# Sums of squares moved ahead of two input tiles, a silu table loaded behind a root, and four squares summed directly on TensorE, in a hybrid decoder layer

## The diff under test

The two sums of squares of x1 on TensorE (`sum_x1`) move from the middle of slab 2 to a place in `up_first`, behind the products of slabs 0 and 1 with input tiles 0 to 5 and ahead of those with tiles 6 and 7. Behind the root ScalarE runs a silu on one column, so that the automatic load of its table stands there. The highs of slabs 4 to 7 (FIRST_UP + PLACES on) stand elsewhere: slab 4 behind the root, slab 5 behind the taps of f = 0, slabs 6 and 7 behind `ff_hi` of f = 0, where 4 and 5 stood behind the root, 6 behind the taps and 7 behind `ff_hi`. At the end GpSimd adds only the pairs (0, 1) and (2, 3), and TensorE sums squares 4, 5, 6 and 7 directly.

```diff
--- before.py
+++ after.py
@@ -1425,6 +1425,9 @@
         DOWN_AHEAD = [(), (1, 2)] + [(f + 1,) for f in range(2, F - 1)] + [()]
         LAST_PAIR = HEADS // 2 - 1
         LAST_GROUPS = [(c, 2) for c in range(0, C - 2, 2)] + [(C - 2, 1), (C - 1, 1)]
+        LAST_SUMS = [(c, "added", c // 2 + 1) for c in range(0, C // 2, 2)]
+        LAST_SUMS += [(c, "squared", C // 4 + 1) for c in range(C // 2, C - 2)]
+        LAST_SUMS += [(C - 2, "squared", C // 2), (C - 1, "squared", C // 2 + 1)]
         sum_ps = psum[:, 7, 0:Q]
         h_sum_ps = psum[:, 4, 0:Q]
 
@@ -1478,7 +1481,7 @@
             for f in range(F):
                 for half in range(2):
                     slabs.low(pool, KV_SLABS + FIRST_UP + PLACES + 2 * f + half)
-            for c in range(0, C - 2, 2):
+            for c in range(0, C // 2, 2):
 
                 pool.wait_ge(x2_squared, c // 2 + 1)
                 g.tensor_tensor(sq[:, c, 0:OWN], sq[:, c, 0:OWN], sq[:, c + 1, 0:OWN], ALU.add).then_inc(x2_added, 1)
@@ -1547,6 +1550,8 @@
                         end = up_tiles(n, part)
                         if part[0] > 0:
                             end.then_inc(raised, 1)
+                    if part[0] == 0:
+                        sum_x1()
 
             def up(f):
                 for half in range(2):
@@ -1556,10 +1561,7 @@
                         pe.wait_ge(ff_split, f - UP_BANKS // 2 + 1)
                     elif n >= UP_BANKS:
                         pe.wait_ge(ff_ready, f - UP_BANKS // 2 + 1)
-                    up_tiles(n, range(2))
-                    if n == 2:
-                        sum_x1()
-                    up_tiles(n, range(2, C)).then_inc(raised, 1)
+                    up_tiles(n, range(C)).then_inc(raised, 1)
 
             def down(f):
                 pe.wait_ge(dn_split, f + 1)
@@ -1590,11 +1592,8 @@
                 if f >= DOWN_LAG:
                     down(f - DOWN_LAG)
 
-            for c in (*range(0, C - 2, 2), C - 2, C - 1):
-                if c < C - 2:
-                    pe.wait_ge(x2_added, c // 2 + 1)
-                else:
-                    pe.wait_ge(x2_squared, C // 2 - 1 + c - (C - 3))
+            for c, done, count in LAST_SUMS:
+                pe.wait_ge(x2_added if done == "added" else x2_squared, count)
                 for t in range(OWN // P):
                     end = nc.tensor.matmul(o_sum_ps[:, t, :], sq[:, c, t * P:(t + 1) * P], ones[:, 0:2], start=c == 0,
                                            stop=c == C - 1)
@@ -1648,8 +1647,8 @@
             act.wait_ge(x1_summed, 1)
             nc.scalar.activation(rms_h[:, :], h_sum_ps, ACT.Sqrt, bias=k["eps"][:, :],
                                  scale=1.0 / D).then_inc(rms_h_ready, 1)
-            for n in range(PLACES, PLACES + 2):
-                slabs.high(act, KV_SLABS + FIRST_UP + n)
+            nc.scalar.activation(rms_o[:, 0:1], k["eps"][:, :], ACT.Silu)
+            slabs.high(act, KV_SLABS + FIRST_UP + PLACES)
             for f in range(F):
                 for half in range(2):
                     n = 2 * f + half
@@ -1659,7 +1658,7 @@
                     nc.scalar.activation(u_sb[:, n % 4, :], psum[:, n % UP_BANKS, HALO:Q], ACT.Copy,
                                          scale=w_conv[:, 2, F * half + f:F * half + f + 1]).then_inc(tap_ready, 1)
                 if f == 0:
-                    slabs.high(act, KV_SLABS + FIRST_UP + PLACES + 2)
+                    slabs.high(act, KV_SLABS + FIRST_UP + PLACES + 1)
                 act.wait_ge(convolved, 4 * f + 4)
                 nc.scalar.activation(psum[:, (2 * f + 1) % UP_BANKS, 0:OWN], u_sb[:, (2 * f + 1) % 4, :],
                                      ACT.Silu).then_inc(gated, 1)
@@ -1669,7 +1668,8 @@
                 nc.scalar.activation(ff_hi[:, f % 2, :], psum[:, 2 * f % UP_BANKS, 0:OWN],
                                      ACT.Copy).then_inc(ff_hi_ready, 1)
                 if f == 0:
-                    slabs.high(act, KV_SLABS + FIRST_UP + PLACES + 3)
+                    for n in (2, 3):
+                        slabs.high(act, KV_SLABS + FIRST_UP + PLACES + n)
                 for ahead in DOWN_AHEAD[f]:
                     down_high(ahead)
                 if f >= 1:
```

## The program it belongs to

```
x = x + mix @ w_o                              # x1 in the kernel
h = rmsnorm(x, g_ffn)
u = causal_dwconv(h @ w_up, w_ffn_conv)        # 3 taps; w_up is 1024 x 5632
a, g = u[..., :2816], u[..., 2816:]
x = x + (silu(g) * a) @ w_down                 # x2 in the kernel
return rmsnorm(x, g_final)                     # x * rsqrt(mean(x*x) + 1e-6) * g
```

## Where the time went without the edit

| what | value |
|---|---|
| median of 3 runs | 606.01 us (605.05 to 610.4) |
| the profiled execution | 604.63 us |
| span of its slowest core (core 1) | 602.8 us |
| spans of all cores | 596.3 to 602.8 us |
| TensorE busy on core 1 | 572.7 us, 95% |
| VectorE, ScalarE, GpSimd busy | 363.2, 307.6, 275.0 us |
| mean granted TensorE clock of core 1 | 0.977 |
| moved by DMA | 104.22 MB, 173 GB/s |

### One profiled run, no edit

How to read it: one execution, slowest core, us unless ns; L and a number is a source line. 1 busy time by engine, 2 the same in 40 slices (tenths; PEclk the granted TensorE clock), 3 DMA queues, 4 the chain that set the end, 5 groups by cost and what they waited for, 6 DMA issues and landing times. The chain is left out here.

```text
span 602.8 us, 10941 instructions; the slowest of 8 cores (596.3 to 602.8 us)
## 1 busy us (share of the span) xinstructions
PE 572.7 (95%) x4250; PEld 545.5 (90%) x4250; DVE 363.2 (60%) x589; ACT 307.6 (51%) x498; POOL 275.0 (46%) x169
## 2 busy tenths in 40 slices
PE   6999899999999987989999999998999999999995
PEld 5899799899998987988988988998999999999995
DVE  2565765565813655687798975676455545554553
ACT  5826145044132622168976787675545555555432
POOL 3841030030007877237564563776555655564402
PEclk9999999999999998899999999997999999999996
DMA  8576253533475798979889970884755545545001
GB/s 232 193 188 193 97 204 124 140 146 134 129 256 157 193 226 181 228 247 215 190 196 213 242 166 11 254 264 117 227 184 211 177 155 193 211 172 178 1 2 70
DMA packets 50443, 104.22 MB, mean 173 GB/s; under 512 B 5404, under 2 KB 25532, under 8 KB 50236
## 3 DMA queue, kind: packets, MB, share of 16 engines
q1 hardware_dynamic: 50104, 103.26, 59.0%
q10 hardware_dynamic: 288, 0.27, 0.1%
HBM read 84.32 MB, written 19.19 MB: 172 GB/s over the span
## 5 line engine op out<-in xcount | busy, mean ns | idle before, releaser
L201 POOL TENSOR_TENSOR w_lo<-w_raw,w_hi 128x1024 fp32r<-128x1024 f32 (+1 forms) x72 | 173.9, 2428 | 138.3 <-ACT w_hi L194 130.3
L194 ACT ACTIVATE w_hi<-w_raw 128x1024 fp32r<-128x1024 f32 (+1 forms) x72 | 75.4, 1058 | 59.3 <-PE psum L86 52.3
L84 PE MATMUL psum<-h_hi,w_hi 128*128 128x258 f32 x352 | 101.4, 288 | 2.8 <-DVE ff_lo L1764 2.8
L86 PE MATMUL psum<-h_hi,w_lo 128*128 128x258 f32 x352 | 100.8, 286 | 0.0
L85 PE MATMUL psum<-h_lo,w_hi 128*128 128x258 f32 x352 | 100.4, 285 | 0.0
L1035 POOL TENSOR_TENSOR p_lo<-p_sb,p_hi 128x516 fp32r<-128x516 f32 x37 | 49.6, 1345 | 52.0 <-ACT p_hi L1176 51.6
L84 PE MATMUL psum<-w_hi,x_hi 128*128 128x260 f32 x256 | 73.1, 285 | 0.0
L86 PE MATMUL psum<-w_hi,x_lo 128*128 128x260 f32 x256 | 72.3, 283 | 0.0
L85 PE MATMUL psum<-w_lo,x_hi 128*128 128x260 f32 x256 | 72.1, 282 | 0.0
L84 PEld LDWEIGHTS psum<-h_hi,w_hi 128*128 128x128 f32 x352 | 67.9, 193 | 3.0 <-issue 2.9
L85 PEld LDWEIGHTS psum<-h_lo,w_hi 128*128 128x128 f32 x352 | 68.1, 194 | 0.0
(11 more groups left out here) (196 smaller groups left out, 1539.9 us busy)
## 6 DMA issues: line engine op xcount, KB each, us to landing
w_raw<-in_w_up SPq DMA_DIRECT2D x44, 512.0 KB, 6.4
dn_raw<-in_w_down SPq DMA_DIRECT2D x22, 512.0 KB, 5.0
v_d<-v_st SPq DMA_DIRECT2D x16, 512.0 KB, 2.7
w_raw<-in_w_own SPq DMA_DIRECT2D x16, 512.0 KB, 7.2
v_h<-v_d SPq DMA_DIRECT2D x8, 1024.0 KB, 9.9
x_raw<-in_x_chunks SPq DMA_DIRECT2D x15, 512.0 KB, 7.2
k_hi_d<-k_hi SPq DMA_DIRECT2D x16, 256.0 KB, 2.6
k_lo_d<-k_lo SPq DMA_DIRECT2D x16, 256.0 KB, 3.3
```

What stands on the lines that cost most here:

```text
L84: nc.tensor.matmul(out, l_hi, r_hi, start=start and n == 0, stop=False)
L86: last = nc.tensor.matmul(out, l_lo, r_hi, start=False, stop=stop and n == len(parts) - 1)
L194: self.nc.scalar.activation(hi, raw, ACT.Copy).then_inc(self.hi_ready, 1)
L201: self.nc.gpsimd.tensor_tensor(lo, raw, hi.bitcast(F32), ALU.subtract).then_inc(self.split, 1)
```

## Expected

TensorE's stall before slab 4 and the low clock behind it were taken as the bound. Idle time 2.56 plus clock 1.60 to 2.75 less 0.2 gave 4.0 to 5.1; 4.7 off 606.01 made 601.3 us, range 599.0 to 604.5.

## Timing with the edit

The edit saved 0.76% of the run time.

The changed kernel takes 601.63 us (median of 8 runs, 599.93 to 603.83) and the kernel before 605.25 us (8 runs, 603.81 to 610.4). The ratio of the runs is 0.9924, 95% interval 0.9900 to 0.9949. Timed a second time, the ratio was 0.9941 (0.9914 to 0.9968). The ratios leave out executions in which cores of one die ran for long at a lower clock, and the medians hold all. So it is faster by some 0.6 to 0.8%, and that is clear of no change, though under 1%.

What follows compares the result with a forecast made beforehand.

Steps and rivals of the forecast that it cites:

- What bounds: TensorE before slab 4: 2.8 us wait for `ff_lo`, then 48 matmuls at low clock, costing 2.75 us (core 1), 1.60 (core 0).
- The sums: TensorE in `up`: sums moved ahead of inputs 6 and 7 start at 398.55, wait 0.29 us; root 1.87 us earlier.
- The table: ScalarE behind the root: load takes 1.28 us, no drain; one-column silu 0.2 us; ScalarE free at 401.6.
- Taps and release: First tap 402.6, convolution ends 404.8, TensorE released 406.69, ready 406.61; slab 4 starts 2.56 us earlier.
- The order of highs: ScalarE's highs 4 to 7 reordered: low parts still in time, costs nothing while a slack of 3 us stands.
- The transfers: Loads of slabs 10 and 11 on SP: costed at nothing; rival, 3%, they become the bound, 613.5 us at 22 us landing.
- The end: Final sums of squares: GpSimd adds two pairs, TensorE four more passes; 0.18 us later, taken as 0.2 us cost.
- The sum: Whole kernel: core 1 gains 2.56 + 2.75 less 0.2, 5.1 us; core 0 2.56 + 1.60 less 0.2, 4.0 us.
- The clock's part: 48 matmuls from slab 4 to `down`: full clock without the idle stretch gains 2.75 us on core 1, 1.60 on core 0.
- the first rival: Before slab 4: gap closes only in part, table switch takes 1.28 us more; gain 2.2 us, 603.8 us; chance 8%.
- the second falls: Slab 4 on: gap closes but clock falls anyway, for the short wait ahead of the sums; 603.6 us; chance 8%.
- nothing changes: Slab 4: something other than `ff_lo` releases it, leaving 0.3 us ahead of the sums and 0.2 at the end; 606.5 us; 4%.

Runs made afterwards that it cites:

- The filled stall: Kernel before plus six extra matmuls on TensorE ahead of slab 4's wait; first up to first down product 21.09 to 21.11 us on all 8 cores, no ratio.

## Review

### Why the prediction was right, and where it was off

**What bounds.** The idle time ahead of slab 4, and the low clock behind it, were the two things to gain, and both were gained. The filled stall shows that the second hangs on the first. The prediction had taken that from one window row and two cores.

**The sums.** Forecast: at 398.55 on core 1's scale, 4.60 us after the first product, with 0.29 us more of waiting. Measured: 4.51 us (399.80 less 395.29) and 0.2 us. The root was to come 5.67 us after it and came at 5.68.

**The table.** Forecast: 1.28 us directly behind the root, with no drain. Measured: the root ends at 401.45, the load runs from 401.47 to 402.75, the one-column silu starts at 402.76 and the high of slab 4 at 402.87. There is no room for a further 1.38 us, so the drain that the Trainium skill names (ScalarE: Activation LUTs, What ACT_TABLE_LOAD costs) is not in this trace, and the measurement decides.

**Taps and release.** Forecast: first tap 8.65 us after the first product, convolution at 10.85, TensorE released at 12.74 and ready at 12.66. Measured: 8.53, then 10.68 (405.97), `ff_lo` at 12.43, and slab 4 at 12.72 in its usual step. So even the 0.1 us that was left ahead of slab 4 was not waited for. The stretch was to be 18.5 us and is 18.50.

**The order of highs.** The prediction said that the new order costs nothing, and that held. The low parts of slabs 4 and 5 ended 11.1 and 13.5 us after the first product (forecast 11.05 and 13.45), and the second `ff` was split at 18.1, where slab 6 started at 21.4. What the new order gains it put in words only, without a figure. It is worth 0.88 us, as much as the table's 0.79. That the old order would have been held up by slab 2, once the sums were early, was not in the prediction.

**The transfers.** Forecast: issued at 413.9, 20.0 us after the first product (414.4 in its rival), landed with slack. The issue of slabs 10 and 11 came at 415.58, 20.3 us after it, and they had landed by 423.0 and 424.3, the first in 7.5 us where 6.4 was the median of the rows. On core 7's scale they were wanted by 427.8, so 3.5 us were left. The least was 2.9 us, on core 2.

**The end.** Forecast: 0.18 us later at full clock. Measured: 3.16 against 2.98 us. This part of the change is a small loss, and the changed kernel would be no worse without it.

**The size.** The term that was mis-sized is the clock's, in the last step from cores to the time. The sum gave 4.0 to 5.1 us, and 4.7 was taken because the slowest core was thought likely to be one that had lost most. The clock's part is 1.3 us in the mean, where the sum had 1.60 and 2.75: two cores of eight lost nothing, five lost 1.5 us and one 2.7. Which core is slowest is decided for the most part by the stages ahead, whose end differs by nearly 5 us between cores, and only in part by the clock. In the profiled execution before, it was the clock: core 1 was slowest, though core 2 reached `up` 0.6 us later. So the gain to expect is near the mean one, 3.7 us, or a little above it. That is argued and not tested. The medians moved by 3.6 us in the first timing (605.25 to 601.63) and by 3.2 in the second (606.19 to 602.95), and the ratios, 0.9924 and 0.9941, make it 4.6 and 3.6 us. Their intervals hold the forecast of 0.992 as well as 3.7 us, 0.994, so it is the cores that show the size, and not the time. That the forecast 601.3 us and the measured 601.63 are so close is luck in part: by the medians the gain was taken 1.1 us too large, and the median it was taken off was 0.8 us too high, 606.01 from 3 runs where 8 gave 605.25. The profiled execution has such luck too. It was to be 599.5 us and was 599.93, but its slowest core was core 7, which reached `up` at 395.29, and not core 1.

**The cases.** The gap closed whole, so the first rival falls. The clock stayed at 1.00 on all 8 cores, and on the 16 of the second timing, behind 0.2 us of waiting ahead of the sums, so the second falls. The transfers and "nothing changes" fall as shown.

### What to carry to other kernels

Where the busiest engine stands idle, price the idle time and the clock behind it apart, core by core: here 2.6 and 1.3 us. Filling the gap with work of no use is a cheap way to measure the second without touching the first. When a chain runs through three engines, look on each for what is done in its time though it was ready earlier or isn't needed yet: here a sum that waited 2.0 us in a queue, a table that could be loaded beside another engine's work, and highs that stood in the queue ahead of what the chain needed. Leaving out any one of them left 0.57 to 1.91 us of the gap, and it went with all three. And where the stages ahead mostly decide which core is slowest, take the mean gain of the cores as the first estimate for the slowest, and not the gain of the core that was slowest in one execution.

### What the runs showed of the hardware

An idle time of TensorE well under the 2.76 us of the kernel before was enough for the low clock, though not on each core. Ahead of the same slab, 1.91 us brought it on 2 cores of 8 (1.5 us each), and 2.76 us on 6 of 8 (1.5 us on five, 2.7 on one). At 1.46, 0.66 and 0.57 us none of the 8 cores had it. Five points can't give a threshold.

At the end the clock falls even while TensorE has one load behind another, as in these sums. In the kernel before it fell among twelve such loads on core 1 and a load took 0.21 us where it took 0.11 at full clock. Seven more matmuls of 128 columns among and behind the sums held it until the root was spread on five cores of eight, and not on the other three.

The extra matmuls of a full float32 operand took 2.77 us for twelve passes of 258 columns, 0.23 us each, where a product in the split format moves on every 0.12 us.
